# A hybrid decoder step on eight cores: the matmuls over a core's own 66 rows load 128 stationary columns instead of 66

## The chip, the cores and the metric

The kernel runs on all eight cores of one Trainium2 chip, each with its own engines: TensorE (PE in the rows; its weight loads are shown apart as PEld), VectorE (DVE), ScalarE (ACT), GpSimd (POOL) and SyncE (SP), which issues the transfers of the weights. The metric is device time in microseconds of the slowest core. The time of the kernel before is the median of three executions.

## The reference

The reference is one step of a decoder layer. Two branches (a gated recurrence over heads, HGRN2, and a gated linear recurrence per channel, RG-LRU) read the same normed input; sigmoid gates merge them; a SwiGLU feed-forward part follows. Everything is in float32.

```python
xn = _rmsnorm(x, n_mix_pre)
proj = xn @ w_in                       # (T, 1024) @ (1024, 8192): q, fp, iv, og, lx, ly, ga, gb
...
out_a = o.reshape(B, T, HG_VW).astype(x.dtype) @ w_pa
...
out_b = (jax.nn.gelu(ly) * h.astype(x.dtype)) @ w_pb
merged = jax.nn.sigmoid(ga) * out_a + jax.nn.sigmoid(gb) * out_b
x = x + _rmsnorm(merged @ w_o, n_mix_post)
hn = _rmsnorm(x, n_ffn_pre)
gate, up = jnp.split(hn @ w_fi, 2, axis=-1)
x = x + _rmsnorm((jax.nn.silu(gate) * up) @ w_fo, n_ffn_post)
```

There are 512 prompt rows and 8 sample rows. The outputs are the new rows and the recurrent states.

## The kernel before

Each core owns 64 prompt rows and 2 sample rows, `M` = 66 in all. The recurrences need the past, so a core also computes the values, keys and inputs of the recurrences for a window of 512 rows. The program has three stretches in this order:

- **The window** (weight units 0 to 11): values and main projections over 512 rows, in `value_tile` (L1262) and `main` (L1306). Their stationary operand has 128 columns. Between them come small matmuls for the gates of the recurrence (L1344) and the keys (L1320, L1331).
- **The own rows** (units 12 to 43, `U_Q` to `U_WO`): eight projections of four units each, all through the function `rows` (L1366). Between the units come the side works of the branches: scores (L1414), turns by transpose (L1373, L1427, L1460), outputs of the heads (L1438 to L1440).
- **The feed-forward part** (33 units): 22 "in" units through the same `rows`, and 11 "out" units through `ffn_out` (L1532, 66 stationary columns too), with two small transposes (L1522) for each of 11 chunks.

A weight unit is 1 MB (128 partitions x 2048 float32). SP fetches it to one of a ring of places in `raw`, `xt` and `late` (L361) as soon as both parts of the unit that lay there before have been split. ACT copies it rounded into `wh` (L468), and DVE subtracts that from the original into `wl` (L295); for units 14 to 43 POOL does the first 320 columns of this subtraction. Three units of `wh` and `wl` are held at a time. A product in float32 quality is three matmuls: high part of the rows by high part of the weights, low by high, high by low. One unit is so 12 matmuls with 512 moving columns: 4 k-tiles by 3.

The own rows lie in `xoh` and `xol` (from the input; POOL copies them there, L420 and L421) or in `turned` (from the turns), each as `[P, KT, M]`: 66 columns for each of 8 k-tiles, one after the other. A k-tile is the stationary operand, and the weights stream past it into one PSUM bank:

```python
o = mm(bank[0:M], x[:, k], w[:, kk * width:(kk + 1) * width],
       start=start and kk == 0 and n == 0, stop=stop and kk == 3 and n == 2)
```

No planner sets the order: every engine's list is written out in its own function and semaphores tie them. POOL works in its written order; so does each other engine.

Of the kernel before, what the change touches and what calls it, by code (L numbers as in the profile page):

```python
# [21 lines left out]
F32R = mybir.dt.float32r  # L22
# [6 lines left out]
P = 128  # L29
D = 1024  # L30
KT = D // P
# [7 lines left out]
M = OWN + NS  # L39
# [20 lines left out]
U_Q, U_LY, U_OG, U_GA, U_GB, U_PB, U_PA, U_WO = (12 + 4 * i for i in range(8))  # L60
# [5 lines left out]
NU = U_FFN + len(FFN_UNITS)  # L66

RAWS, PARTS = 3, 3

SLOTS = 2 * NH  # L70

# [34 lines left out]
def pool_cols(u):  # L106

    return POOL_COLS if U_Q + 2 <= u < U_FFN else 0


def high_count(u, piece):

    return piece + 1 if u == 0 else len(FIRST_PIECES) + len(PIECES) * (u - 1) + piece + 1
# [45 lines left out]
def decoder(nc, wts, w0_in, xt_in, xo_in, xtok_in, prm_in, gw_in, later_in, first_in, gains_in, ident_in, masks_in, shg_in,  # L159
            y_out, hg_p, hg_s, tail_out):  # L160
    with ExitStack() as ctx:
        def sb(name, shape, dt=F32):
            return ctx.enter_context(nc.sbuf_tensor(name, shape, dt))
# [3 lines left out]
        def E(name):  # L167
            if name not in sems:
                sems[name] = ctx.enter_context(nc.semaphore(name))
            return sems[name]  # L170
# [19 lines left out]
        AT = sb("AT", [P, SEQ])  # L190
        H = sb("H", [P, KT, M])

        with nc.sbuf_tensor("turned", [P, 4, KT, M], F32R) as turned:
            pass
        conv_mem = sb("conv_mem", [P, 4 * KT * M])
        Tb = [[turned[:, 2 * i + a] for a in range(2)] for i in range(2)]
        xoh = sb("xoh", [P, KT, M], F32R)
        xol = sb("xol", [P, KT, M], F32R)
        xp, xf = conv_mem[:, 0:NX], conv_mem[:, NX:NX + 3 * NXF].rearrange("p (s t) -> p s t", s=3)
        hdh, hdl = (x[:, 0:6].rearrange("p (s k) t -> p s k t", s=3) for x in (xoh, xol))  # L200
        a2 = sb("a2", [P, W])
# [2 lines left out]
        ones = sb("ones", [P, P])  # L204
# [15 lines left out]
        banks = [ctx.enter_context(nc.psum_tensor(f"bank{i}", [P, 512], F32))[:, :] for i in range(4)]  # L220
# [73 lines left out]
        def make_low(eng, u, c0, c1):  # L294
            return eng.tensor_tensor(wl[:, u % PARTS, c0:c1], raw_unit(u)[:, c0:c1], wh[:, u % PARTS, c0:c1].bitcast(F32), SUB)  # L295

        def used(eng, u):

            eng.wait_ge(E("unit_used"), u + 1)
# [30 lines left out]
        def heads(ap):  # L330
            return ap.rearrange("p (h t) -> p h t", h=NH)
# [60 lines left out]
        @block.gpsimd  # L392
        def _(eng):
            cp = eng.tensor_copy

            def low(u):

                if pool_cols(u):
                    eng.wait_ge(E("hi_ready"), high_count(u, 0))
                    make_low(eng, u, 0, pool_cols(u)).then_inc(E(f"lo_ready{u % PARTS}"), 1)  # L400

            eng.memset(xp[:, 0:CW - 1], 0.0).then_inc(E("xp_zeroed"), 1)
            eng.memset(AT[:], 0.0).then_inc(E("zeroed"), 1)
            for i in range(2):
                eng.memset(KP[i][:, PRE:SEQ], 0.0).then_inc(E("zeroed"), 1)

            eng.wait_ge(E("masks_in"), 16)
            for i in range(LEVELS):
                n = OWN if i == 0 else OWN // 2
                at = 0 if i == 0 else OWN + (i - 1) * n  # L410
                cp(heads(mask(i)), KO[:, at:at + n].unsqueeze(1).to_broadcast([P, NH, n])).then_inc(E("masks_ready"), 1)

            eng.wait_ge(E("later_in"), 16)
            cp(WW[:, PRE - 1:PRE], later[:, KT - 1:KT]).then_inc(E("zeroed"), 1)

            def own_rows(k):

                eng.wait_ge(E("xl_ready"), k + 1)
                for dst, src in ((xoh, xgh), (xol, xgl)):
                    cp(dst[:, k, 0:OWN], src[:, k, PRE:SEQ].bitcast(F32))  # L420
                    o = cp(dst[:, k, OWN:M], src[:, k, 0:NS].bitcast(F32))  # L421
                o.then_inc(E("xo_ready"), 1)

            def carried(n):

                eng.wait_ge(E("xs_ready"), n + 1)
                eng.wait_ge(E("cst_ready"), n + 1)
                cp(tail[:, n, 3:6], xp[:, SEQ:SEQ + CW - 1])  # L428
                cp(tail[:, n, 6:12].rearrange("p (b j) -> p b j", b=NS),
                   xp[:, SEQ + CW - 1:NX].rearrange("p (b j) -> p b j", j=CW)[:, :, 1:CW]).then_inc(E("tail_ready"), 1)  # L430

            for k in range(KT):
                own_rows(k)
            for n in range(KT):
                carried(n)
            for u in range(U_Q + 2, U_FFN):
                low(u)
                if u == U_LY + 3:

                    used(eng, U_Q - 1)  # L440
                    eng.wait_ge(E("s0_evac"), 2)
                    eng.memset(QZ, 0.0).then_inc(E("qz_zeroed"), 1)
                if u == U_PB + 4:

                    eng.wait_ge(E("so_done"), 1)
                    eng.dma_start(XO, xo_in).then_inc(E("xo_in"), 16)
                    eng.dma_start(V[0:M, 1:3, :], gains_in).then_inc(E("gains_in"), 16)


            eng.wait_ge(E("h_ready"), KT)  # L450
            eng.wait_ge(E("tail_ready"), KT)
            cp(tail[:, :, 0:3], H[:, :, OWN - 1:M]).then_inc(E("tail_done"), 1)
            eng.wait_ge(E("tail_done"), 1)
            eng.wait_ge(E("send_ready"), 1)
            eng.wait_ge(E("ss_ready"), 4)
            raw_in(eng, NU - 1)
            eng.dma_start(hg_s, SS).then_inc(E("out"), 16)
            eng.dma_start(hg_p, S0[:]).then_inc(E("out"), 16)
            eng.dma_start(tail_out, tail[:]).then_inc(E("out"), 16)
            eng.wait_ge(E("out"), 16 * 3)  # L460
# [786 lines left out]
        def _(eng):  # L1247
            mm = eng.matmul

            def unit_in(u):  # L1250
                if u:
                    eng.wait_ge(E(f"lo_ready{u % PARTS}"), low_count(u))
                return wh[:, u % PARTS], wl[:, u % PARTS]
# [100 lines left out]

            def rows(u, bank, k0, act, ready, free, width=512, start=False, stop=False):

                h, l = unit_in(u)
                if free:
                    eng.wait_ge(*free)
                xh, xl = act  # L1360
                for kk in range(4):
                    k = k0 + kk
                    if kk == 0 and ready:
                        eng.wait_ge(*ready)
                    for n, (x, w) in enumerate(((xh, h), (xl, h), (xh, l))):
                        o = mm(bank[0:M], x[:, k], w[:, kk * width:(kk + 1) * width],  # L1366
                               start=start and kk == 0 and n == 0, stop=stop and kk == 3 and n == 2)
                end_unit(o)

# [117 lines left out]
                for f in side.get(u, ()):  # L1487
                    f()

            xo = (xoh, xol)  # L1490
            for g, u0 in enumerate((U_Q, U_LY, U_OG, U_GA, U_GB, U_PB, U_PA)):
                act = {U_PB: Tb[1], U_PA: Tb[0]}.get(u0, xo)
                for hf in range(2):

                    free = {0: (E(f"fp_free{hf}"), NH // 2), 1: (E("q_rows"), hf + 1), 2: (E("ly_rows"), hf + 1),
                            3: (E("og_rows"), hf + 1), 4: (E("ga_rows"), hf + 1), 5: (E("gb_rows"), hf + 1),
                            6: (E(f"row_free{hf}"), 1)}[g]
                    ready = {U_Q: (E("xo_ready"), KT), U_PB: (E("gg_low"), 1), U_PA: (E("ol_ready"), 2)}.get(u0)
                    for part in range(2):
                        u = u0 + 2 * hf + part  # L1500
                        rows(u, banks[hf], 4 * part, act, ready, None if part else free, start=part == 0, stop=part == 1)
                        after(u)
            for part in range(2):
                for hf in range(2):
                    u = U_WO + 2 * part + hf
                    rows(u, banks[hf], 4 * part, Tb[1], (E("ml_ready"), part + 1), None if part else (E(f"row_free{hf}"), 2),
                         start=part == 0, stop=part == 1)
                    after(u)

# [28 lines left out]
            for j, (kind, c, part) in enumerate(FFN_UNITS):  # L1538
                u = U_FFN + j
                if kind == "in":  # L1540
                    free = None
                    if part == 0:
                        free = (E(f"row_free{c}"), 3) if c < 2 else (E("hd_ready"), c - 1)
                    rows(u, banks[c % 2], 4 * part, Tb[0], (E("hl_ready"), part + 1), free, start=part == 0, stop=part == 1)
                else:
                    ffn_out(u, c)
                for c in range(NFC):
                    if u == turn_after(c):
                        turn_hidden(c)
# [119 lines left out]
```

## Time and profile before

| | |
|---|---|
| median of 3 executions | 407.14 us (405.46 to 407.64) |
| the profiled execution | 406.5 us |
| its slowest core (core 2), span | 404.7 us |
| its other cores, spans | 400.8 to 404.2 us |
| PE, DVE, ACT, POOL busy on core 2 | 93%, 82%, 64%, 22% |
| moved by DMA on core 2 | 90.62 MB, mean 224 GB/s |

The span runs from the first to the last instruction of a core; 1.8 us of the execution lie outside it. A busy share is a mean over the three stretches above, which have different limits; the matmuls are pipelined, so that a busy TensorE need not be at its peak.

### The profile page before, as it was taken

How to read it: one execution, taken by the hardware profiler on the slowest of the kernel's cores; microseconds unless marked ns; L12 is line 12 of the kernel's file. 1: busy time of each engine (PE TensorE's matmuls, PEld its weight loads, DVE VectorE, ACT ScalarE, POOL GpSimd, SP SyncE). 2: the span in 40 equal slices, each digit the busy share in tenths (PEclk: the TensorE clock that was granted, in tenths of full speed). 3: DMA queues.
4: the chain of work that ended last, by engine and by line, in shares of the span. 5: the costliest groups of instructions: out<-in, count | busy, mean ns of one | idle time of the engine just before them, and what ended most of it. 6: DMA issues, size and time to landing. Idle time of an engine off the chain costs nothing. (4 is left out here: it accounts for less than half of the span.)

```text
span 404.7 us, 5069 instructions; the slowest of 8 cores (400.8 to 404.7 us)
## 1 busy us (share of the span) xinstructions
PE 375.2 (93%) x1804; PEld 260.9 (64%) x1804; DVE 332.4 (82%) x520; ACT 260.7 (64%) x360; POOL 87.1 (22%) x101
## 2 busy tenths in 40 slices
PE   2989899999999999989999999989969999999884
PEld 2768678888888888755566666555535555555452
DVE  3553916699799799799999979799889999988793
ACT  5549442474663763387786666867589878776681
POOL 0004700101002002135737513493600000000010
PEclk9999999999999999999999999999989999999999
DMA  7999263212232120599887462999999999999952
GB/s 202 334 304 346 103 223 104 104 28 93 91 104 61 45 104 0 186 306 321 266 273 235 183 213 98 294 337 282 350 338 340 342 345 347 344 343 310 341 237 83
DMA packets 14592, 90.62 MB, mean 224 GB/s; under 512 B 1933, under 2 KB 2317, under 8 KB 4261
## 3 DMA queue, kind: packets, MB, share of 16 engines
q1 hardware_dynamic: 14055, 87.87, 64.8%
q0 software_dynamic: 512, 2.43, 1.8%
q8 instruction: 14, 0.23, 0.2%
q14 instruction: 11, 0.09, 0.1%
HBM read 88.40 MB, written 1.89 MB: 223 GB/s over the span
## 5 line engine op out<-in xcount | busy, mean ns | idle before, releaser
L468 ACT ACTIVATE wh<-raw 128x1024 fp32r<-128x1024 f32 (+1 forms) x100 | 98.7, 1033 | 46.4 <-PE bank L1306 22.5
L295 DVE TENSOR_TENSOR wl<-raw,wh 128x1024 fp32r<-128x1024 f32 (+2 forms) x100 | 112.8, 1168 | 16.6 <-ACT wh L468 16.3
L1366 PE MATMUL bank<-wh,turned 128*66 128x512 f32 x272 | 86.5, 399 | 4.6 <-DVE wl L295 1.7
L1366 PEld LDWEIGHTS bank<-wh,turned 128*66 128x66 f32 x272 | 36.6, 138 | 31.1 <-DVE wl L295 4.7
L1366 PE MATMUL bank<-wl,turned 128*66 128x512 f32 x136 | 53.9, 396 | 0.0
L1306 PE MATMUL bank<-xgh,wh 128*128 128x512 f32 x128 | 52.2, 408 | 0.0
L1306 PE MATMUL bank<-xgh,wl 128*128 128x512 f32 x128 | 49.9, 390 | 0.0
L1306 PE MATMUL bank<-xgl,wh 128*128 128x512 f32 x128 | 49.9, 390 | 0.0
L295 POOL TENSOR_TENSOR wl<-raw,wh 128x320 fp32r<-128x320 f32 x17 | 35.8, 2106 | 55.9 <-ACT wh L468 55.9
L295 DVE TENSOR_TENSOR wl<-xt,wh 128x1024 fp32r<-128x1024 f32 (+1 forms) x36 | 42.2, 1205 | 5.7 <-ACT wh L468 5.5
L468 ACT ACTIVATE wh<-xt 128x1024 fp32r<-128x1024 f32 x36 | 36.1, 1051 | 13.6 <-PE bank L1366 7.1
L1366 PE MATMUL bank<-wh,xoh 128*66 128x512 f32 x80 | 32.6, 407 | 2.0 <-DVE wl L295 2.0
L1366 PE MATMUL bank<-wh,xol 128*66 128x512 f32 x80 | 31.5, 394 | 0.0
L1366 PE MATMUL bank<-wl,xoh 128*66 128x512 f32 x80 | 31.4, 393 | 0.0
L1306 PEld LDWEIGHTS bank<-xgh,wl 128*128 128x128 f32 x128 | 24.0, 188 | 5.2
L1306 PEld LDWEIGHTS bank<-xgh,wh 128*128 128x128 f32 x128 | 24.1, 188 | 5.0 <-issue 0.2
L1366 PEld LDWEIGHTS bank<-wl,turned 128*66 128x66 f32 x136 | 18.7, 138 | 13.2 <-issue 0.6
L1306 PEld LDWEIGHTS bank<-xgl,wh 128*128 128x128 f32 x128 | 24.1, 188 | 4.9 <-issue 0.2
L428 POOL COPY tail<-conv_mem 128x3 f32<-128x3 f32 x8 | 5.1, 642 | 98.7 <-DVE conv_mem L923 84.0
L295 DVE TENSOR_TENSOR wl<-late,wh 128x1024 fp32r<-128x1024 f32 (+1 forms) x20 | 23.1, 1188 | 2.6 <-ACT wh L468 2.3
L468 ACT ACTIVATE wh<-late 128x1024 fp32r<-128x1024 f32 x20 | 20.0, 1049 | 8.0 <-DMA late<-in_wts 4.3
L1262 PE MATMUL bank<-wh,xgh 128*128 128x512 f32 x32 | 13.4, 417 | 9.6 <-DVE wl L295 9.6
(242 smaller groups left out, 662.0 us busy)
## 6 DMA issues: line engine op xcount, KB each, us to landing
raw<-in_wts SPq DMA_DIRECT2D x48, 1024.0 KB, 9.8
xt<-in_wts SPq DMA_DIRECT2D x18, 1024.0 KB, 12.5
late<-in_wts SPq DMA_DIRECT2D x10, 1024.0 KB, 11.3
xt<-in_xt SPq DMA_DIRECT2D x8, 256.0 KB, 6.8
V<-in_xtok SPq DMA_DIRECT2D x1, 2048.0 KB, 19.7
raw<-in_w SPq DMA_DIRECT2D x4, 256.0 KB, 6.0
gw<-in_gw SPq DMA_DIRECT2D x1, 1024.0 KB, 22.4
gw<-in_shg SPq DMA_DIRECT2D x1, 1024.0 KB, 6.8
```

The costliest lines, as they stand in the source:

```text
L295: return eng.tensor_tensor(wl[:, u % PARTS, c0:c1], raw_unit(u)[:, c0:c1], wh[:, u % PARTS, c0:c1].bitcast(F32), SUB)
L428: cp(tail[:, n, 3:6], xp[:, SEQ:SEQ + CW - 1])
L468: act(wh[:, u % PARTS, c0:c1], raw_unit(u)[:, c0:c1], AF.Copy).then_inc(E("hi_ready"), 1)
L1262: o = mm(banks[4 * hf + t], x[:, k, cols], w[:, kk * 512:(kk + 1) * 512], start=k == 0 and n == 0, stop=k == KT - 1 and n == 2)
L1306: o = mm(main_bank(i), w[:, cols], x[:, k], start=k == 0 and n == 0, stop=k == KT - 1 and n == 2)
L1366: o = mm(bank[0:M], x[:, k], w[:, kk * width:(kk + 1) * width], start=start and kk == 0 and n == 0, stop=stop and kk == 3 and n == 2)
```

## The change

The tiles of the own rows get 62 columns more behind the last k-tile (`WIDE` = 8 x 66 + 62 = 590), which POOL fills with ones. A matmul of `rows` then takes 128 columns from the start of its k-tile on: its own 66, and the first 62 of what follows, which is the next k-tile or the fill. It writes 128 partitions of the bank instead of 66. Partitions 66 to 127 hold numbers that nobody reads. Of the four k-tiles in a unit of the first half (0 to 3), the last one keeps 66 columns; in a unit of the second half (4 to 7) all four take 128, the last one with the fill. So 9 of 12 matmuls change in a unit of the first half and 12 of 12 in one of the second: 567 of the 648 matmuls of `rows`. `ffn_out` is left as it was.

```diff
+WIDE = KT * M + P - M
...
-        Tb = [[turned[:, 2 * i + a] for a in range(2)] for i in range(2)]
-        xoh = sb("xoh", [P, KT, M], F32R)
-        xol = sb("xol", [P, KT, M], F32R)
+        xo_high, xo_low = sb("xo_high", [P, WIDE], F32R), sb("xo_low", [P, WIDE], F32R)
...
+            eng.wait_ge(E("eps_ready"), 1)
+            for x in (xo_high, xo_low):
+                cp(x[:, KT * M:WIDE], ones[:, 0:WIDE - KT * M]).then_inc(E("pad_ready"), 1)
             eng.memset(AT[:], 0.0).then_inc(E("zeroed"), 1)
...
+                if u == U_GA:
+
+                    eng.wait_ge(E("outer_done"), 4)
+                    for x in WIDE_OF[0] + WIDE_OF[1]:
+                        cp(x[:, KT * M:WIDE], ones[:, 0:WIDE - KT * M]).then_inc(E("pad_ready"), 1)
...
+                    m = M if k == 3 else P
...
-                        o = mm(bank[0:M], x[:, k], w[:, kk * width:(kk + 1) * width],
+                        o = mm(bank[0:m], x[:, k * M:k * M + m], w[:, kk * width:(kk + 1) * width],
...
+            eng.wait_ge(E("pad_ready"), 2)
...
+                if u0 == U_PB:
+                    eng.wait_ge(E("pad_ready"), 6)
```

The fill adds six copies to POOL's list. The first two stand at its start, in the program's first microseconds. POOL's list there, of before:

```order
L402 MEMSET conv_mem 128x3
L403 MEMSET AT 128x512
L405 MEMSET hgtmp 128x64 x2
L411 CAST masks<-KO 128x512 [waits masks_in]
L411 CAST masks<-KO 128x256 x6
```

and of the change, where `xo_high` and `xo_low` are the new names of `xoh` and `xol`:

```order
L409 MEMSET conv_mem 128x3
L412 CAST xo_high<-ones 128x62 [waits eps_ready]
L412 CAST xo_low<-ones 128x62
L413 MEMSET AT 128x512
L415 MEMSET hgtmp 128x64 x2
L421 CAST masks<-KO 128x512 [waits masks_in]
L421 CAST masks<-KO 128x256 x6
```

The copies stand ahead of what POOL did first, behind a wait for DVE's tile of ones; the next wait, for the masks, comes after them as before.

The other four stand in the stretch of the own rows, behind POOL's part of the subtraction for unit 24 (`U_GA`). POOL's list from the clearing of `QZ` (`late`) on, of before: units 20, 21, 22, and then 23, 24 and 25 in one row, and 26 and 27.

```order
L442 MEMSET late 128x1056 [waits s0_evac,unit_used]
L295 TENSOR_TENSOR wl<-raw,wh 128x320 [waits hi_ready]
L295 TENSOR_TENSOR wl<-xt,wh 128x320 [waits hi_ready]
L295 TENSOR_TENSOR wl<-late,wh 128x320 [waits hi_ready]
L295 TENSOR_TENSOR wl<-raw,wh 128x320 [waits hi_ready] x3
L295 TENSOR_TENSOR wl<-xt,wh 128x320 [waits hi_ready]
L295 TENSOR_TENSOR wl<-late,wh 128x320 [waits hi_ready]
```

and of the change:

```order
L452 MEMSET late 128x1056 [waits s0_evac,unit_used]
L302 TENSOR_TENSOR wl<-raw,wh 128x320 [waits hi_ready]
L302 TENSOR_TENSOR wl<-xt,wh 128x320 [waits hi_ready]
L302 TENSOR_TENSOR wl<-late,wh 128x320 [waits hi_ready]
L302 TENSOR_TENSOR wl<-raw,wh 128x320 [waits hi_ready] x2
L457 CAST turned<-ones 128x62 [waits outer_done]
L457 CAST turned<-ones 128x62 x3
L302 TENSOR_TENSOR wl<-raw,wh 128x320 [waits hi_ready]
```

The subtraction for unit 25 and all behind it now stand behind four copies and a wait for the outer products of the sample rows. The number and the order of PE's matmuls are unchanged.

## Rows read from the trace of the kernel before

**Rows 1.** The chain that ended last on core 2: start us, length us, what.

```profile
226.86 2.93 PE bank L1366 x12
...
250.96 2.93 PE bank L1366 x12
...
293.41 3.03 PE bank L1366 x12
...
300.95 12.69 PE bank L1366 x48
...
366.05 16.45 DMA xt<-in_wts
...
390.53 8.32 PE gra L1532 x36
```

**Rows 2.** Stretches of 10 us of core 2, by engine.

```profile
core 2: us, PE busy (x) PEld busy (x) DVE busy (x) ACT busy (x) POOL busy (x), PEclk, DMA share, GB/s
...
210.00:220.00 10.00, 9.80 (x65) 6.22 (x64) 10.00 (x20) 6.70 (x9) 7.29 (x3) 1.00 0.69 242
...
240.00:250.00 10.00, 10.00 (x63) 6.16 (x61) 7.70 (x12) 6.54 (x9) 3.22 (x2) 1.00 0.34 122
...
370.00:380.00 10.00, 8.93 (x41) 5.00 (x39) 7.87 (x9) 6.68 (x9) 0.00 (x0) 1.00 1.00 330
```

**Rows 3.** Who waited for whom on core 2, 262 to 404 us: total us, times, longest.

```profile
ACT wh L468 <- DMA xt<-in_wts: 5.6, 5, 1.9
```

**Rows 4.** The chain of core 1, where the feed-forward part begins.

```profile
299.68 13.86 PE bank L1366 x48
```

**Rows 5.** Span and mean granted clock of core 1.

```profile
core 1: 401.3 us, clock 0.987
```

**Rows 6.** PE on core 2 in time order, matmuls with 66 columns: start us, length us.

```profile
222.47 0.45 PE L1366 MATMUL bank<-wh,xoh 128*66 128x512 f32 x1
...
231.06 0.39 PE L1366 MATMUL bank<-wh,xol 128*66 128x512 f32 x1
...
236.16 0.39 PE L1366 MATMUL bank<-wl,xoh 128*66 128x512 f32 x1
```

**Rows 7.** The same with 128 columns, from the second one after a break.

```profile
88.93 0.40 PE L1306 MATMUL bank<-xgl,wh 128*128 128x512 f32 x1
...
92.15 0.39 PE L1306 MATMUL bank<-xgh,wh 128*128 128x512 f32 x1
...
93.97 0.40 PE L1306 MATMUL bank<-xgh,wl 128*128 128x512 f32 x1
```

**Rows 8.** Weight loads by line and form: busy us, mean ns.

```profile
L1306 PEld LDWEIGHTS bank<-xgl,wh 128*128 128x128 f32 x128 | 24.1, 188 | 4.9 <-issue 0.2
...
L1366 PEld LDWEIGHTS bank<-wh,xol 128*66 128x66 f32 x80 | 10.9, 137 | 6.0
```

**Rows 9.** POOL on core 2 in time order: start us, length us, idle before.

```profile
36.31 2.67 POOL L411 CAST masks<-KO 128x512 uint8<-128x512 f32 x7 [34.84 <-DMA KO<-in_masks]
...
39.06 0.23 POOL L420 CAST xoh<-xgh 128x64 fp32r<-128x64 f32 x1
...
45.59 1.25 POOL L420 CAST xol<-xgl 128x64 fp32r<-128x64 f32 x1
...
188.37 7.39 POOL L295 TENSOR_TENSOR wl<-raw,wh 128x320 fp32r<-128x320 f32 x1 [3.56 <-ACT wh L468]
...
213.50 3.89 POOL L295 TENSOR_TENSOR wl<-raw,wh 128x320 fp32r<-128x320 f32 x1 [2.38 <-ACT wh L468]
```

**Rows 10.** Core 2 around its one fall of the clock, columns as in rows 2.

```profile
300.00:304.00 4.00, 3.12 (x10) 1.73 (x9) 3.14 (x5) 3.16 (x6) 0.00 (x0) 0.57 1.00 346
```

**Rows 11.** PE in that stretch, in time order: start us, length us.

```profile
302.26 1.06 PE L1366 MATMUL bank<-wh,turned 128*66 128x512 f32 x2
303.11 0.63 PE L1366 MATMUL bank<-wl,turned 128*66 128x512 f32 x1
```

**Rows 12.** The stretch of the window on core 2, columns as in rows 2.

```profile
60.00:160.00 100.00, 100.00 (x480) 84.08 (x479) 86.29 (x162) 54.48 (x81) 9.19 (x16) 1.00 0.21 74
```

More of the change, by code:

```diff
@@ L191, in decoder, with tiles @@
         H = sb("H", [P, KT, M])
-        with nc.sbuf_tensor("turned", [P, 4, KT, M], F32R) as turned:
+        with nc.sbuf_tensor("turned", [P, 4, WIDE], F32R) as turned:
             pass
-        conv_mem = sb("conv_mem", [P, 4 * KT * M])
-        Tb = [[turned[:, 2 * i + a] for a in range(2)] for i in range(2)]
-        xoh = sb("xoh", [P, KT, M], F32R)
-        xol = sb("xol", [P, KT, M], F32R)
+        conv_mem = sb("conv_mem", [P, 4 * WIDE])
+        xo_high, xo_low = sb("xo_high", [P, WIDE], F32R), sb("xo_low", [P, WIDE], F32R)
+        def tiles(x):
+            return x[:, 0:KT * M].rearrange("p (k t) -> p k t", t=M)
+        WIDE_OF = [[turned[:, 2 * i + a] for a in range(2)] for i in range(2)]
+        Tb = [[tiles(x) for x in pair] for pair in WIDE_OF]
+        xoh, xol = tiles(xo_high), tiles(xo_low)
         xp, xf = conv_mem[:, 0:NX], conv_mem[:, NX:NX + 3 * NXF].rearrange("p (s t) -> p s t", s=3)
@@ L1488, in after @@
                     f()
-            xo = (xoh, xol)
+            xo = (xo_high, xo_low)
+            eng.wait_ge(E("pad_ready"), 2)
             for g, u0 in enumerate((U_Q, U_LY, U_OG, U_GA, U_GB, U_PB, U_PA)):
-                act = {U_PB: Tb[1], U_PA: Tb[0]}.get(u0, xo)
+                act = {U_PB: WIDE_OF[1], U_PA: WIDE_OF[0]}.get(u0, xo)
+                if u0 == U_PB:
+                    eng.wait_ge(E("pad_ready"), 6)
                 for hf in range(2):
@@ L1505, in _ @@
                     u = U_WO + 2 * part + hf
-                    rows(u, banks[hf], 4 * part, Tb[1], (E("ml_ready"), part + 1), None if part else (E(f"row_free{hf}"), 2),
+                    rows(u, banks[hf], 4 * part, WIDE_OF[1], (E("ml_ready"), part + 1), None if part else (E(f"row_free{hf}"), 2),
                          start=part == 0, stop=part == 1)
@@ L1543, in _ @@
                         free = (E(f"row_free{c}"), 3) if c < 2 else (E("hd_ready"), c - 1)
-                    rows(u, banks[c % 2], 4 * part, Tb[0], (E("hl_ready"), part + 1), free, start=part == 0, stop=part == 1)
+                    rows(u, banks[c % 2], 4 * part, WIDE_OF[0], (E("hl_ready"), part + 1), free, start=part == 0, stop=part == 1)
                 else:
```

## The prediction

> **What bounds the kernel now.** I read the chain that ended last, then the stretches of 10 us, the waits, and the instructions in time order.
>
> The chain of the slowest core, core 2, reaches back to about the middle of the span. It begins with VectorE's work, whose last piece the scores (L1414) ahead of unit 26 wait for. From unit 26, at 226.86 us, to the end of unit 30, at 253.89, it is TensorE without a gap: scores, turns, heads and five units of own rows, of which the first and the last are shown [rows 1]. This is the only long stretch of `rows` on the chain ahead of the feed-forward part in which TensorE itself sets the pace.
>
> From 260 us on the transfers of the weights are the limit. In the twelve stretches of 10 us from 260 to 380 us the DMA engines' busy share reads 0.98 to 1.01; in the last of them TensorE is down to 8.93 of 10 us [rows 2]. Before that they had room: 0.69 and 0.34 at 210 and 240 us [rows 2], because the ring of places was full. The chain of core 2 ends in such transfers: the one issued at 366.05 us landed 16.45 us later, behind others in the queue, and behind it come only a unit's split, one turn and matmuls of `ffn_out` [rows 1], which the change leaves alone. ScalarE waits for landings in this stretch: 5.6 us in five waits for the places in `xt` [rows 3], and there are two more rows like it, for the places in `raw` and `late`. So on core 2 a faster TensorE behind 260 us waits longer for its data.
>
> Core 1 is the other kind. Its chain from 299.68 us on is TensorE alone, 13.86 us for the first four units and so on to the end [rows 4], but it ends at 401.3 us [rows 5], 3.4 us ahead of core 2. What it gains doesn't show in the time of the slowest core.
>
> **The change, part by part.**
>
> *Pace of the matmuls.* From 231.06 to 236.16 us 22 steps from one 66-column matmul to the next take 5.10 us: 0.232 us each [rows 6]. With 128 columns the same number of steps, from 88.93 to 93.97 us, takes 5.04 us: 0.229 us; the last eight, from 92.15 us on, take 1.82 us: 0.2275 us [rows 7]. So the wide form isn't slower in a run; it may be faster by 3 to 4.5 ns a matmul. I can't see in the trace whether this comes from the width or from where the columns start (the wide tiles begin at multiples of 66, those of the window at multiples of 128), so the bounds are 0 and 4.5 ns, and I take 3 ns. Units 26 to 30 hold 9 + 12 + 9 + 12 + 9 = 51 wide matmuls: 0.15 us (0 to 0.23). All 567 would give 1.7 us (0 to 2.6), of which the rest lies where VectorE or the transfers set the pace.
>
> *The first load of a unit.* A load of 128 columns takes 188 ns and one of 66 takes 137 [rows 8]. Inside a run the load lies beside the matmul before it, since 0.188 us is less than the step of 0.23. Behind a side work the run starts anew, and 51 ns may stand open. Four of the five units on the chain (all but unit 28, which follows unit 27 directly) start so: 0 to 0.2 us; I take half, 0.1 us.
>
> *The two copies at POOL's start.* They are as long as POOL's copies of 64 columns, 0.23 us [rows 9], and POOL waits 34.84 us for the masks behind them [rows 9]: nothing. Without that cover they would cost 0.5 us of POOL. TensorE's new wait for them comes at unit 12, long after.
>
> *The four copies at unit 24.* The price of one lies between 0.23 us and 1.25 us, which the same copy took beside VectorE's subtractions [rows 9]. VectorE is 10.00 of 10 us busy here [rows 2], so I take 1.2 us each, 4.8 in all. POOL was idle for 2.38 us at this place, before unit 25 [rows 9]; the rest, 2.4 us, delays its part of unit 25 from 217.39 us (213.50 + 3.89) to 219.8. TensorE began that unit at 222.47 [rows 6]. Units 26 and 27 are late by as much and have slack of the same kind. The place that unit 25 frees is asked for a little later, while the DMA engines have room [rows 2]. Nothing on the chain, then; bounds 0 and the rival below. The wait for the outer products and TensorE's second wait for the fill are long fulfilled when they come.
>
> *Sum.* −0.15 + 0.1 = −0.05 us on the chain up to 254 us, between −0.23 and +0.2; behind 260 us nothing on core 2. The profiled execution took 406.5 us, so the sum says 406.4 to 406.5. That execution lies 0.6 us below the median of the runs shown, 407.14; for a median I say **407.0 us**.
>
> *A rule against the change.* In the stretch of 60 to 160 us TensorE runs dense matmuls with 128 columns on all eight cores, and the granted clock reads 1.00, the level of 2.4 GHz, on core 2 [rows 12] as on the seven others. The Trainium skill ("TensorE: Matmul & The Clock Gate", Part 1) says that dense matmuls on three or more cores of a die bring the clock of that die to 13/16, and that this limit acts on current. As an estimate from that page, a step of 0.232 us would become 0.285 us and all 567 some 30 us longer. The trace of the window does not agree with it here, with its 1.00; the sum goes by the trace.
>
> **The rivals.**
>
> *Faster: TensorE's pace reaches the end.* If the transfers only look full and follow TensorE's pace through the ring of places, the whole gain of up to 2.6 us counts. And if the wider matmuls also kept the clock up at 300 us, where the granted clock was 0.57 on core 2 [rows 10] and one step took (303.11 − 302.26)/2 = 0.425 us at the level of 1.2 GHz [rows 11], the seven steps that the 3.12 us of busy time there hold would save 0.19 us each, 1.3 us. Together −3.9 us: 403.1 us against the median. For it speaks core 1's chain; against it the waits for landings [rows 3], and that the fall of the clock follows a gap from 296.44 us to 300.95 [rows 1], in which TensorE waits for the residual rows and turns them; the change shortens nothing in it. Chance 0.15.
>
> *Slower: POOL.* POOL's work can stand much longer beside VectorE: one subtraction took 7.39 us [rows 9]. The point from which it decides is 2.38 us of idle time and 222.47 − 217.39 = 5.08 us of slack, 7.5 us for four copies, 1.9 us each. At 2.5 us each unit 25 is late by 2.5 us, and with it the scores that VectorE waits for: 409.6 us. Against it: in the row at 213.50 us the subtraction of five times the width took 3.89 us. Chance 0.08.
>
> *Slower: the clock falls more often.* With the wide loads the clock could fall to 1.2 GHz in other places too. A fall as long as the one seen costs about 1.3 us where TensorE sets the pace; two of them between 226 and 254 us make 409.6 us. Against it speaks the window [rows 12]. Chance 0.09. The skill's rule above belongs here, and its far end is part of this chance.
>
> **How the numbers follow.** A measurement of this kernel can tell about 0.5%, 2 us, from no change. Forecast (the chain is where it was, 405.5 to 408.3): 0.68. The rival on the faster side 0.15, the two on the slower side 0.17 together. The range runs to most of the rivals, 403.2 to 410.3 us; what is left out is the far end of each, about 0.1 together. Faster by over 0.5%: 0.16, with a small part of the forecast's own spread; within 0.5%: 0.66; slower: 0.18.
>
> **What would show it.** In the profile after: loads of 128 columns at about 188 ns in `rows`; steps of 0.227 to 0.232 us; four copies at about 211 us that end by 216, and unit 25 still begun without a wait for POOL; the granted clock at 1.00 from 20 to 296 us; the DMA share at 1.00 from 260 to 380 us on the slowest core, with transfers still in its chain and longer waits of ScalarE for landings. I am wrong if the slowest core's chain becomes TensorE alone and the time falls, if POOL stands in the chain near 222 us, or if the clock falls inside the own rows.

## The result, and the profile after

The change makes the kernel slower: its ratio to the kernel before is 1.017, 95% interval 1.0133 to 1.0208, which is about 7 us on 407.1. Forecast were 407.0 us and no change. Executions in which cores of a die ran at a lower clock are left out of every time and ratio of whole executions, here and below: five of these eight (in the profiled one cores 6 and 7 read 0.81 from 322 us on), two of six in e8, seven of eight in e9. The other three took 412.60 to 415.73 us. The profile is read on core 2 (410.3 us).

POOL in time order around the four copies (start us, length us, idle before). Behind the first dots the four copies stand one by one:

```profile
211.17 1.43 POOL L302 TENSOR_TENSOR wl<-raw,wh 128x320 fp32r<-128x320 f32 x1 [4.04 <-ACT wh L483]
212.56 15.39 POOL L457 CAST turned<-ones 128x62 fp32r<-128x62 f32 x4
227.91 0.85 POOL L302 TENSOR_TENSOR wl<-raw,wh 128x320 fp32r<-128x320 f32 x1
228.72 0.86 POOL L302 TENSOR_TENSOR wl<-xt,wh 128x320 fp32r<-128x320 f32 x1
...
212.56 1.91 POOL L457 CAST turned<-ones 128x62 fp32r<-128x62 f32 x1
...
214.41 3.83 POOL L457 CAST turned<-ones 128x62 fp32r<-128x62 f32 x1
...
218.19 9.58 POOL L457 CAST turned<-ones 128x62 fp32r<-128x62 f32 x1
...
227.71 0.23 POOL L457 CAST turned<-ones 128x62 fp32r<-128x62 f32 x1
```

Four copies of 62 columns took 15.4 us: 1.91, 3.83, 9.58 and 0.23. The nearest copies of before had taken 0.23 to 1.25 us [rows 9]. POOL's part of unit 25, which had ended at 217.39 us, ended at 228.76. Of this, 1.65 us was there ahead of the copies: the part of unit 24 began at 211.17 us in place of 209.52. On every core the four copies took 15.3 to 15.4 us and TensorE waited 5.6 to 5.7.

TensorE in time order there: the scores behind unit 24, then unit 25 and the scores behind it, and last the scores behind unit 26.

```profile
222.01 1.12 PE L1431 MATMUL bank<-late,KO 128*64 128x32 f32 x16
228.81 0.79 PE L1383 MATMUL bank<-wh,xo_high 128*128 128x512 f32 x1 [5.69 <-POOL wl L302]
229.40 0.63 PE L1383 MATMUL bank<-wh,xo_low 128*128 128x512 f32 x1
229.83 0.63 PE L1383 MATMUL bank<-wl,xo_high 128*128 128x512 f32 x1
...
234.23 1.25 PE L1431 MATMUL bank<-late,KO 128*64 128x32 f32 x16
...
238.37 1.12 PE L1431 MATMUL bank<-late,KO 128*64 128x32 f32 x16
```

The bracket names what the idle time ended with: 5.69 us of waiting for POOL's subtraction. Behind it the step is 0.43 us, as in the fall of the clock that the kernel before had at 300 us [rows 11]. The stretches show that fall (columns as in rows 2; PEclk is the third number from the end):

```profile
210.00:220.00 10.00, 10.00 (x76) 7.92 (x76) 10.00 (x19) 7.01 (x8) 8.83 (x4) 1.00 0.64 220
220.00:230.00 10.00, 4.31 (x28) 3.19 (x28) 7.67 (x15) 3.30 (x5) 10.00 (x5) 0.89 0.13 57
230.00:240.00 10.00, 10.00 (x58) 7.45 (x57) 4.27 (x9) 5.51 (x8) 1.55 (x2) 0.77 0.59 210
...
222.00:228.00 6.00, 1.13 (x17) 1.01 (x16) 5.67 (x10) 2.00 (x2) 6.00 (x3) 0.98 0.00 0
228.00:234.00 6.00, 5.19 (x12) 3.79 (x12) 0.00 (x0) 0.00 (x0) 2.41 (x3) 0.50 0.54 165
```

From 228 to 234 us the granted clock is 0.50, the level of 1.2 GHz, and VectorE and ScalarE do nothing at all. VectorE in time order shows how far the wait spreads:

```profile
225.66 2.01 DVE L302 TENSOR_TENSOR wl<-late,wh 128x704 fp32r<-128x704 f32 x2
235.51 0.43 DVE L1037 TENSOR_TENSOR late<-late,tot 128x256 f32<-128x256 f32 x1 [7.84 <-PE bank L1431]
```

VectorE waits 7.84 us for the scores behind unit 25. Its last subtraction ended at 227.67 us, and the third copy at 227.77 (218.19 + 9.58): it stood until VectorE stopped.

The wide matmuls themselves did what was said of them, but without the gain in pace. Their loads, and a run of them without a break:

```profile
L1383 PEld LDWEIGHTS bank<-wh,turned 128*128 128x128 f32 x238 | 44.7, 190 | 14.3 <-issue 1.5 <-POOL wl L302 1.2 <-DVE wl L302 0.6
...
239.76 0.39 PE L1383 MATMUL bank<-wh,xo_low 128*128 128x512 f32 x1
...
244.38 0.40 PE L1383 MATMUL bank<-wh,xo_high 128*66 128x512 f32 x1
```

Between the last two rows lie 20 steps, 4.62 us: 0.231 us each, against 0.232 with 66 columns [rows 6]. Over the whole of the own rows (166 to 296 us, steps at full clock on cores 0, 2 and 4) the mean is 0.2315 to 0.2317 us before and 0.2312 to 0.2317 in the change: no difference that can be told.

The chain of core 2, which now reaches back to the copies, and its end:

```profile
212.60 15.34 POOL turned L457 x4
...
309.26 12.95 PE bank L1383 x48
...
396.08 8.37 PE gra L1552 x36
```

From the start of the feed-forward part to the end of the last matmul it is TensorE alone, 95.2 us (396.08 + 8.37 − 309.26). Before it was 97.9 us (390.53 + 8.32 − 300.95) with waits for transfers [rows 1]. So 2.7 us of the loss came back on this core, whose chain no longer passes through transfers. What freed it is not shown: the transfers did not run ahead during the wait, as the DMA share from 222 to 228 us is 0.00.

### The profile page after: what moved, and what is told of

It reads as the page before. It is cut to its first block, busy times and chain, and to the rows that moved or that the text cites. A ratio compares the mean times of both kernels' runs of the same rounds, so it can differ in the third digit from the quotient of the medians.

```text
span 419.8 us, 5077 instructions; the slowest of 8 cores (407.1 to 419.8 us)
## 1 busy us (share of the span) xinstructions
PE 390.3 (93%) x1804; PEld 302.2 (72%) x1804; DVE 331.7 (79%) x520; ACT 261.1 (62%) x360; POOL 97.4 (23%) x107
## 4 chain that ended last, share of the span: by engine, by line
PE 69%; DMA 8%; DVE 7%; POOL 7%; ACT 4%; issue 2%; SPq 2%; DVEq 0%; ACTq 0%
PE bank L1383 27%; PE bank L1321 21%; PE gra L1552 8%; DMA V<-in_xtok 5%; DMA late<-in_wts 4%; POOL turned L457 4%; POOL wl L302 3%; DVE wl L302 2%; ACT wh L483 2%; PE bank L1346 1%; PE gra L1359 1%; PE gix L1359 1%; PE gra L1277 1%; PE gix L1277 1%; PE gra L1455 1%
## 5 line engine op out<-in xcount | busy, mean ns | idle before, releaser
L1383 PE MATMUL bank<-wh,turned 128*128 128x512 f32 (+1 forms) x272 | 92.3, 423 | 2.6 <-POOL wl L302 1.0
L1383 PEld LDWEIGHTS bank<-wh,turned 128*128 128x128 f32 (+1 forms) x272 | 53.8, 200 | 17.5 <-issue 1.5
L1383 PE MATMUL bank<-wl,turned 128*128 128x512 f32 (+1 forms) x136 | 57.0, 419 | 0.0
L302 DVE TENSOR_TENSOR wl<-xt,wh 128x1024 fp32r<-128x1024 f32 (+1 forms) x36 | 43.1, 1231 | 5.7 <-ACT wh L483 5.5
L1383 PE MATMUL bank<-wh,xo_high 128*128 128x512 f32 x80 | 34.3, 429 | 7.5 <-POOL wl L302 5.6
L1383 PE MATMUL bank<-wl,xo_high 128*128 128x512 f32 x80 | 32.5, 406 | 0.0
L1383 PE MATMUL bank<-wh,xo_low 128*128 128x512 f32 x80 | 32.4, 405 | 0.0
L1383 PEld LDWEIGHTS bank<-wl,turned 128*128 128x128 f32 (+1 forms) x136 | 27.2, 200 | 7.1
L438 POOL COPY tail<-conv_mem 128x3 f32<-128x3 f32 x8 | 4.8, 599 | 95.2 <-DVE conv_mem L938 80.2
L1383 PEld LDWEIGHTS bank<-wh,xo_high 128*128 128x128 f32 x80 | 15.0, 188 | 12.7 <-POOL wl L302 5.7
```

The source lines that it names most:

```text
L1383: o = mm(bank[0:m], x[:, k * M:k * M + m], w[:, kk * width:(kk + 1) * width], start=start and kk == 0 and n == 0, stop=stop and kk == 3 an ...
```

## The experiments

Two theories stood at the start: that the loss is POOL's four copies, and that the wide loads cost something of their own, by the clock or the step. The kernels ran in three groups (e1 to e4, e5 to e8, e9 and e10), each on one chip with the kernel before.

**The wide matmuls without the fill (e1).**

```diff
-                for kk in range(4):
+                for j, kk in enumerate((3, 0, 1, 2) if k0 else (0, 1, 2, 3)):
                     k = k0 + kk
-                    m = M if k == 3 else P
+                    m = M if k % 4 == 3 else P
...
-            eng.wait_ge(E("eps_ready"), 1)
-            for x in (xo_high, xo_low):
-                cp(x[:, KT * M:WIDE], ones[:, 0:WIDE - KT * M]).then_inc(E("pad_ready"), 1)
...
-                if u == U_GA:
-
-                    eng.wait_ge(E("outer_done"), 4)
-                    for x in WIDE_OF[0] + WIDE_OF[1]:
-                        cp(x[:, KT * M:WIDE], ones[:, 0:WIDE - KT * M]).then_inc(E("pad_ready"), 1)
```

> The wide matmuls without any fill: k-tiles 3 and 7 keep 66 columns, the other six take 128, and the six copies of POOL with their two waits are gone. In units of the second half k-tile 7 is multiplied first, so that a wide matmul closes the bank. Theory (the loss is POOL's four copies): no wait for POOL in front of unit 25, no second fall of the clock near 225 us, and a time within 0.5% of the kernel before, about 407 us. Rival (the wide loads themselves cost, by the clock or by the step): about 414 us, as in the change.

Measured: ratio 0.9999 (0.9975 to 1.0023). No wait for POOL ahead of unit 25 and no fall of the clock between 210 and 295 us on any core. With 486 of the 648 matmuls wide, the time is that of the kernel before. The wide matmuls neither cost nor bring anything that shows, to within 0.25%.

**The copies without the wide matmuls (e2).**

```diff
-                    m = M if k == 3 else P
+                    m = M
```

> The copies without the wide matmuls: all tiles and all six copies as in the change, but every matmul of the own rows takes 66 columns. Theory: the four copies take about 15 us, unit 25 waits for POOL for about 5.6 us, the clock falls once at 225 us, and the time is that of the change, about 414 us. Rival (the wide matmuls cost): about 407 us.

Measured: 1.0152 (1.012 to 1.0184). POOL on its slowest core, what TensorE waited for between 200 and 262 us (total us, times, longest), and the stretch with the fall of the clock:

```profile
212.60 15.28 POOL L457 CAST turned<-ones 128x62 fp32r<-128x62 f32 x4
227.84 0.85 POOL L302 TENSOR_TENSOR wl<-raw,wh 128x320 fp32r<-128x320 f32 x1
```

```profile
PE bank L1383 <- POOL wl L302: 5.7, 1, 5.7
```

```profile
227.00:233.00 6.00, 4.25 (x10) 2.40 (x11) 0.78 (x1) 0.00 (x0) 3.34 (x4) 0.50 0.32 115
```

The copies, the wait and the fall of the clock are those of the change, with 66 columns in every matmul. The first theory holds, the second falls.

**Memsets in place of the copies (e3).**

```diff
                     for x in WIDE_OF[0] + WIDE_OF[1]:
-                        cp(x[:, KT * M:WIDE], ones[:, 0:WIDE - KT * M]).then_inc(E("pad_ready"), 1)
+                        eng.memset(x[:, KT * M:WIDE].bitcast(F32), 1.0).then_inc(E("pad_ready"), 1)
```

> The change with the four copies at unit 24 turned into four memsets of the same 128x62 elements: POOL writes as much as before but reads nothing. Theory A (a POOL instruction that reads SBUF waits while VectorE works on two operands in SBUF): the four take under 1 us together, as the memset of 128x1056 that took 0.97 us in the kernel before while VectorE was full; about 407 us. Theory B (any POOL instruction beside a full VectorE waits some 4 us): again about 15 us and 414 us.

Measured: 1.0014 (0.9982 to 1.0047). POOL at the same place:

```profile
211.13 1.42 POOL L302 TENSOR_TENSOR wl<-raw,wh 128x320 fp32r<-128x320 f32 x1 [4.05 <-ACT wh L483]
212.49 0.39 POOL L457 MEMSET turned<- 128x62 f32 x4
215.16 3.66 POOL L302 TENSOR_TENSOR wl<-raw,wh 128x320 fp32r<-128x320 f32 x1 [2.28 <-ACT wh L483]
```

0.39 us for the same four writes, 15.4 us with reads. What was held up beside VectorE is the instruction that reads SBUF, and not the one that only writes it. VectorE's work there is mostly subtractions and products of two operands in SBUF. The Trainium skill ("SBUF — State Buffer", "Who interferes with whom") says that a VectorE instruction with two inputs in SBUF contends with a GpSimd instruction that reads SBUF, and not with one that only writes it. These runs agree with both halves, with 15.4 and 0.39 us; that it is the two inputs of VectorE's instructions was not tried by itself.

**One copy in place of four (e4).**

```diff
-                    for x in WIDE_OF[0] + WIDE_OF[1]:
-                        cp(x[:, KT * M:WIDE], ones[:, 0:WIDE - KT * M]).then_inc(E("pad_ready"), 1)
+                    n = WIDE - KT * M
+                    cp(turned[:, :, KT * M:WIDE], ones[:, 0:n].unsqueeze(1).to_broadcast([P, 4, n])).then_inc(E("pad_ready"), 4)
```

> The change with the four copies at unit 24 written as one copy of 128x4x62 elements: the same bytes read and written, one instruction instead of four. If the price is per instruction (a wait for VectorE's next pause, some 4 us), this copy takes about 4 us, 2.4 us of them in POOL's idle time, unit 25 is begun without a wait, and the time is about 407 us. If the price is per element, it takes about 15 us and the time is about 414 us.

Measured: 1.0031 (1.0007 to 1.0055). On the slowest core the copy of four times the width:

```profile
211.96 2.06 POOL L457 CAST turned<-ones 128x248 fp32r<-128x248 f32 x1
214.64 2.94 POOL L302 TENSOR_TENSOR wl<-raw,wh 128x320 fp32r<-128x320 f32 x1 [0.61 <-ACT wh L483]
...
223.44 6.20 POOL L302 TENSOR_TENSOR wl<-late,wh 128x320 fp32r<-128x320 f32 x1 [2.15 <-ACT wh L483]
229.60 7.02 POOL L302 TENSOR_TENSOR wl<-raw,wh 128x320 fp32r<-128x320 f32 x1
```

The price isn't per element: 248 columns took 2.06 us, where the first copy of 62 in the change took 1.91. Unit 25 was begun in time. But two later subtractions took 6.20 and 7.02 us, TensorE waited 1.8 us for the second of them on seven of the eight cores, and on five the clock fell once near 238 us. The 0.3% fits this, which was not expected; that POOL's list, a little later, met VectorE in another phase is an argument and was not tried.

**Two copies (e7).**

```diff
+                    n = WIDE - KT * M
+                    for i in range(2):
+                        cp(turned[:, 2 * i:2 * i + 2, KT * M:WIDE], ones[:, 0:n].unsqueeze(1).to_broadcast([P, 2, n])).then_inc(E("pad_ready"), 2)
```

in place of the four.

> The change with the four copies at unit 24 written as two copies of 128x2x62 elements. Theory A (POOL's reads get in only at chance pauses of VectorE, two of them before 218.3 us and then none until VectorE itself waits): POOL's part of unit 25, third in the queue, stands until about 226 us, TensorE waits over 4 us in front of unit 25, and the time is near that of the change, 412 to 414 us. Theory B (each instruction has its price of some 3.8 us): the two end at about 218.3 us, unit 25's part by 222, no wait over 0.5 us, and about 407 us.

Measured: 1.003 (0.9995 to 1.0065). POOL on core 2:

```profile
210.65 4.94 POOL L458 CAST turned<-ones 128x124 fp32r<-128x124 f32 x2
215.56 1.50 POOL L302 TENSOR_TENSOR wl<-raw,wh 128x320 fp32r<-128x320 f32 x1
217.39 2.89 POOL L302 TENSOR_TENSOR wl<-xt,wh 128x320 fp32r<-128x320 f32 x1 [0.34 <-ACT wh L484]
```

Two cost 4.94 us, and unit 25's part still ended at 217.06. Theory A is wrong as put: the third read in the queue wasn't held up here. Theory B is right that no wait follows, but 3.8 us each isn't the price either: 1.97 and 3.03 us here, up to 9.58 in the change. How long one read stands depends on where VectorE is, and I can't derive it from the rows.

**TensorE kept at work during the wait (e5).**

```diff
                         u = u0 + 2 * hf + part
+                        if u == U_GA + 1:
+                            for _ in range(24):
+                                mm(banks[4], xo_high[:, 0:P], xo_high[:, 0:512], start=True, stop=True)
```

> The change with 24 added matmuls of 512 columns into a bank that is free there, right in front of unit 25, so that TensorE works while it would wait for POOL; their results are read by nobody. At 0.23 us each they take 5.5 us, as long as the wait was. Theory (the fall of the clock after the wait is a cost of its own): the granted clock stays at 1.00 around 228 us, unit 25 takes 2.8 us instead of 5.1, and the time is some 2.3 us below that of the change, about 412 us. Rival (the wait alone counts, and what follows unit 25 would wait for VectorE anyway): about 414 us.

**The change again, beside it (e8).**

> The change itself once more, beside the others: about 414 us, 1.7% over the kernel before.

Measured: 1.0143 (1.0102 to 1.0184) with the added matmuls, 413.74 to 415.87 us (median 414.6 of five). The change on the same chip took 415.84 to 420.68 us (median 417.1 of four, 1.019 of the kernel before's 409.3). The added matmuls and the stretch behind them, on core 2 of e5:

```profile
222.35 5.76 PE L1523 MATMUL gra<-xo_high 128*128 128x512 f32 x24
228.03 0.50 PE L1383 MATMUL bank<-wh,xo_high 128*128 128x512 f32 x1
...
231.02 1.12 PE L1431 MATMUL bank<-late,KO 128*64 128x32 f32 x16
...
235.04 1.12 PE L1431 MATMUL bank<-late,KO 128*64 128x32 f32 x16
```

```profile
228.00:234.00 6.00, 6.00 (x37) 4.79 (x37) 1.83 (x5) 2.82 (x4) 2.66 (x3) 1.00 0.79 310
```

With 24 matmuls that nobody needs the granted clock stayed at 1.00, and unit 25 took 3.0 us to the next scores instead of 5.4. The medians are 2.5 us apart, but the ranges touch. The traces tell it more sharply. From the start of POOL's part of unit 24 to the scores behind unit 26 (on core 2 of the change from 211.17 to 238.37 us, 27.20 us) the eight cores took:

| kernel | least to most, us |
|---|---|
| the kernel before | 20.2 to 20.3 |
| memsets in place of the copies (e3) | 20.1 |
| the change with 24 added matmuls (e5) | 24.5 to 24.6 |
| the change (profile above, e8, e9) | 26.0 to 27.3 |
| the copies without the wide matmuls (e2, e10) | 25.8 to 27.4 |

So the loss has two parts: the wait itself, 4.5 us (e5 against e3), and the fall of the clock behind it, 1.4 to 2.8 us by core, 2.0 in the mean, where 2.3 were expected. The first is less than the 5.7 us of waiting, as TensorE came to the scores behind unit 24 0.9 us sooner than in e3 (10.8 against 11.7 us from the same start). Together they make 6.5 us, about the whole loss in time.

**The start of the columns (e6).** Every matmul of the own rows takes its columns from the start of k-tile 0; the fill is by memsets, as in e3.

```diff
-                        o = mm(bank[0:m], x[:, k * M:k * M + m], w[:, kk * width:(kk + 1) * width],
+                        o = mm(bank[0:m], x[:, 0:m], w[:, kk * width:(kk + 1) * width],
```

> The wide matmuls with the fill by memset, and every matmul of the own rows takes its columns from the start of k-tile 0 instead of its own k-tile (this leaves out the products of the other k-tiles). Theory A (the start of the columns sets the step between matmuls: 0.232 us where they start at odd multiples of 66, 0.227 in the window): 0.227 us a step in the own rows. Theory B (it is not the start): 0.232 us, as with the wide matmuls before. The time is within 0.5% of the kernel before in both.

The mean step was 0.2304 to 0.2307 us in the own rows (cores 0, 2 and 4, 166 to 296 us) and 0.232 in the feed-forward part: the start of the columns makes 1 ns of the 4 at most. Why the own rows run at 0.232 and the settled window at 0.2275 us [rows 7] stays open; by the steps of the change it isn't the width either. (Its one time that counts, 410.2 us, allows no verdict.)

**The change and the copies alone on one chip (e9, e10).** Both kernels unchanged.

> The change on the same chip as the copies without the wide matmuls. If the wide matmuls cost nothing of their own, both have the same ratio to the kernel before, between 1.015 and 1.024. If they add to the loss, this one is higher by some 0.8%, as 1.024 stood to 1.015 on different chips.

> The copies without the wide matmuls, beside the change on the same chip: the same ratio as the change if the wide matmuls cost nothing, some 0.8% lower if they do.

Measured: 414.44 us for the change, in the one execution that counts; 411.82 to 415.20 us in six executions of the copies alone, 1.0153 (1.0117 to 1.0189). The change lies inside that range, and in the table above the two agree on all cores. So nothing shows that the wide matmuls add to the loss behind a wait, though one execution can't exclude a little. Without the wait they add nothing that shows (e1, e3).

No version beats the kernel before: e1 and e3 are level with it.

## Why the prediction was wrong

- **What bounds the kernel: partly right.** VectorE's work and POOL's share of it set the pace up to unit 26, and unit 25 had little slack. That transfers bound core 2 behind 260 us is borne out by the 2.7 us that came back there after the wait. But the path ahead of 226 us, where the change added POOL's copies, was called free.
- **Pace of the matmuls: the bounds held, the value didn't.** Taken were 3 ns a matmul, 0.15 us; measured is no gain that can be told, in the steps or in the time (e1).
- **The first load of a unit and the two copies at the start: not contradicted.** The two copies took 0.23 and 0.24 us and POOL waited behind them as before. The first loads are too small to be told: e1 and e3 are level with the kernel before only to within some 0.3%.
- **The four copies at unit 24: this is the step that failed.** The prediction put one copy between 0.23 and 1.25 us and took 1.2, 4.8 us in all, with the slack of unit 25 to cover it. Measured were 15.4 us, 3.8 each on average. The mistake lies in the row that was taken. The 1.25 us came from another stretch, at 45 us. The row that counted was the one at the very place, 3.89 us for unit 25's subtraction [rows 9], and it was read as a price for five times the width. e4 shows that width has next to no part in it (248 columns in 2.06 us), so that row was a price for one instruction that reads beside this work of VectorE, though not a fixed one (1.91 to 9.58 us while VectorE worked on). The trace of before had it too, just ahead of the copy of 1.25 us, with 2 columns in place of 64:

```profile
44.47 1.18 POOL L421 CAST xoh<-xgh 128x2 fp32r<-128x2 f32 x1
```

- **The rival with POOL, chance 0.08, was what happened.** Its point of decision, 7.5 us for all the copies, lies between what was measured: no wait with 4.94 us (e7), a wait with 15.4 (the change). Its price, 2.5 us late and 409.6 us, was too low twice: the wait alone cost 4.5 us, and the fall of the clock behind it, some 2 us by e5, was not in the sum.
- **The clock: right for the window, wrong for the cause.** In the traces of e1 and e3 the granted clock stayed at 1.00 under wide loads from 60 to 295 us. It fell behind the wait, in the change as in e2 without a wide matmul.

## What to carry to other kernels

Price an added instruction of POOL by what instructions of POOL take at that very place, beside the same work of VectorE, and count instructions that read SBUF, not elements; a fill by a constant should be a memset, or one copy in place of four. A wait of some 6 us on TensorE isn't over when it ends: look in the rows behind it for a fall of the clock, and add that (some 2 us here). Where a forecast rests on the slack of a step, hold it against the longest row of the kind that could use the slack up, here 7.39 us for one instruction.

## What the runs showed of the hardware that was not expected

- Four POOL copies of 128x62 took 15.4 us beside a full VectorE, one of them 9.58 us, until VectorE stopped; the same four writes as memsets took 0.39 us, one copy of 128x248 2.06 us.
- Loads of 128 stationary columns in place of 66 cost nothing that shows, with 190 ns a load against a step of 231 ns: time ratio 0.9999 (e1).
- 24 matmuls that nobody needs, put into a wait, took 2.0 us off the stretch behind it in the mean of the cores: the granted clock stayed at 1.00, and the steps at 0.23 us in place of 0.43.
